# u and K tiles in turn with two u buffers, and adaLN calls of four blocks at 28 places in place of two blocks at 56

## The chip, the cores and the metric

The program runs on all eight NeuronCores of one Trainium2 chip, once on each, with no exchange between them. Every core holds the whole prompt's projections and its own 64 prompt rows and 8 decode rows for the rest. The metric is the device time of the slowest core, in microseconds (us); the median of the runs before is 1102.93.

## The reference, cut to what matters

```python
mod = (silu(c) @ w_ada + b_ada)            # 2048 x 12288: six vectors of 2048 per sequence
shift1, scale1, gate1, shift2, scale2, gate2 = split(mod)
h = LN(x) * (1 + scale1) + shift1          # needs the first third of mod
q, k, v, f_logit, u = split(h @ w_in)      # widths 1024, 1024, 1024, 8, 1024
logf = log_sigmoid(f_logit + b_f)          # cumulated: the forget gate of the attention
att = attention(q, k, v, logf)             # prompt, and decode over a paged cache
bu = einsum(u, B)                          # S5 SSM: 64 groups, 64 complex states each
h_t = lam * h_(t-1) + bu_t                 # a scan over 512 positions
ssm = glu(gelu(C h + d * u))
x = LN(alpha * x + (1 + gate1) * concat(att, ssm) @ w_o)
x = LN(alpha * x + (1 + gate2) * relu((LN(x) * (1 + scale2) + shift2) @ w_up)**2 @ w_down)
```

## The kernel before

All arithmetic is float32. A weight matrix is split on the chip into a high part and a low part (`w_high` on ScalarE, line 402; `w_low` on VectorE, line 408), and TensorE makes three fast products of them. The weights of all projections come as a stream of 354 **slots** of 128 x 1024 floats (512 KB), loaded by the SP queue in order (`w_load`). Slots 0 to 33 are the **projection stage**: 17 tiles of 128 output columns, two slots a tile, for all 520 rows (`proj_mm`: 48 matmuls a slot, lines 714 and 715, which write two PSUM banks alternately by tile). Then come q (slots 34 to 49, `q_mm`, line 832), v (50 to 65), the output projection and the feed-forward layer.

In the projection stage the tiles are u (tiles 0 to 7), the forget logits f (tile 8) and K (9 to 16). TensorE does more than these tiles there. After certain groups of six matmuls, numbered `k8` = 0 to 7 within a slot, `between(g, k8)` puts in:

- **adaLN calls** (`ada_mm`, line 436): the product of silu(c) with two blocks of 512 KB of `w_ada`, in four column strips of the array of 32 columns each. The first 64 of the 192 blocks are used before the stage; the next 112, in 56 calls, at 56 places in slots 3 to 32; the last 16 in slots 51 to 58. The POOL queue loads the blocks in order (`ada_load`, line 421) into the buffers `adr`; a block is loaded when the call that used its buffer has ended (semaphore `ada_used`). In the stage the ring has four buffers.
- **SSM pairs** (`ssm_in`, lines 915 and 916): 32 products of two SSM groups each, one in each slot from 6 on and a second one in slots 9, 14, 22 and 28, at `k8` 3 and 7. Pair n needs `ssm_take(n-1)` of ScalarE, which empties PSUM (lines 925 and 928), and that needs `tree(n-3)` of VectorE, because two buffers `bub` take turns (lines 948 to 950, twelve operations a pair). It also needs `u_rows(n)` of ScalarE (line 889) and, for every fourth pair, `u_split` of VectorE (lines 873 and 874), which takes a new u tile from `uT`.

Each engine does its work in the order written. For slot s, VectorE does `w_low(s+2)`, then what leaves PSUM (`u_out` of a u tile or `f_out`, both wait for TensorE's end of the slot), then the trees of the slot's pairs, with `u_split` after pairs 1, 5, 9 and so on. ScalarE does `w_high(s+2)`, the slot's pairs, then the copy of a K tile or its part of f (`f_act`). `f_out` (line 743 to 762) is a chain of small operations with two round trips to ScalarE.

```python
for gp in PAIRS.get(s, ()):
    tree(e, own, gp)
    if gp % 4 == 1 and gp + 3 < GP:
        u_split(e, own, (gp + 3) // 4)
```

Of the kernel before, what the change touches and what calls it, by code (L numbers as in the profile page):

```python
# [34 lines left out]
H = 8  # L35
# [26 lines left out]

UT, FT_, KT_, VT_ = range(0, 8), range(8, 9), range(9, 17), range(17, 25)
EARLY = 3
# [98 lines left out]
ADA_SLOT += [(0, 1, 2, NADR + NADR1 if n < 12 else 5)[n % 4] for n in range(PAGES)] + [n % NPG for n in range(PAGES)]  # L163
ADA_COUNT, ADA_BEFORE = ring_use(ADA_SLOT)
# [13 lines left out]
def program(nc, a, o):  # L178
    with ExitStack() as ctx:
# [18 lines left out]
        def const(name, shape, dt=F32):  # L198
# [67 lines left out]
        X0 = AD0 + AD_SIZE  # L266
        R0 = X0 + X_SIZE
        assert base + R0 + R_SIZE <= end, (R0 + R_SIZE - (end - base))

# [4 lines left out]
        raw += [at(f"rawm{i}", [P, SW], M0 + 12800 + 4096 * i) for i in range(NRAWM)]  # L274
        raw += [at(f"rawn{i}", [P, SW], R0 + 24576 + 4096 * i) for i in range(NRAWN)]
        raw += [at(f"rawp{i}", [P, SW], R0 + 57600 + 4096 * i) for i in range(NRAWP)]
# [5 lines left out]
        adr = [at(f"adr{i}", [P, 2, CW], x) for i, x in enumerate(  # L282
            [AD0 + 4096 * i for i in range(NADR)] + [R0 + 4096 * i for i in range(NADR1)] +
            [W0 + 4096 * (NRAW - 1)])]
# [13 lines left out]

        kT = at("kT", [P, H, NR_], R0)
        uT = at("uT", [P, 8, NR_], R0 + 16640)  # L300
        bub = [at(f"bub{i}", [P, 2, O0], R0 + 33280 + 3584 * i) for i in range(2)]
# [9 lines left out]
        B3 = [at(f"B3{i}", [96, 2, P], R0 + 70272 + 1024 * i, F32R) for i in range(NB3)]  # L311
        lt = [at(f"lt{i}", [H, NR_], R0 + 2080 * (5 + i)) for i in range(3)]
        qrow = at("qrow", [OWN, CW], R0 + 16640)

        pT = [at(f"pT{i}", [P, 4, P], R0 + 16640 + 2048 * i) for i in range(4)]
        vtok = [at(f"vtok{i}", [P, 4, 2 * DH], R0 + 24832 + 4096 * i) for i in range(2)]
        qpad = at("qpad", [P, H, 3, NQ], R0 + 73024)
# [6 lines left out]
        vs = at("vs", [NQ, AW], R0 + 33024)  # L324
        sc = at("sc", [P, PAST], R0)
        Dk = at("Dk", [P, 512], R0 + 12288)
        gfin = at("gfin", [P, CW], R0 + 14336)
        Cb = at("Cb", [P, GP, 2, 32], R0 + 39488)
# [12 lines left out]

        xo, g1r, rt = (at(n, [r, D], R0 + 8192 * i) for i, (n, r) in enumerate((("xo", OWN), ("g1r", OWN), ("rt", P))))
        pick = at("pick", [P, OWN], R0 + 57600 + 4096 * NRAWP)
# [383 lines left out]
        def u_out(e, c):  # L727

            proj_done(e, c)
            s0, s1 = proj_src(c)  # L730
            for i, s in enumerate((s0, s1[:, 0:256])):
                V.tensor_tensor(uT[:, 7 - c, 256 * i:256 * i + 256].rearrange("p (b t) -> p b t", t=NO),
                                s.rearrange("p (b t) -> p b t", t=NO),
                                vm8[:, 4 * i:4 * i + 4].unsqueeze(2).to_broadcast([P, 4, NO]), ALU.mult)
            V.tensor_copy(uT[:, 7 - c, SEQ:], s1[:, 256:]).then_inc(S("pj_ev"), 1)

        def f_out(e, own):
# [5 lines left out]
            V.tensor_scalar(lg[:, 0:HALF[0]], s0[0:H, :], bfc[:, 0:1], None, ALU.add)  # L743
            V.tensor_scalar(lg[:, HALF[0]:], s1[0:H, :], bfc[:, 0:1], None, ALU.add).then_inc(S("pj_ev"), 1)
            e.wait_ge(S("pj_ev"), c + 1)
            e.wait_ge(S("lf_act"), 1)
# [17 lines left out]
        def f_act(e):  # L764
            e.wait_ge(S("pj_ev"), FT_[0] + 1)
            nc.scalar.activation(lt[0][:, :], lg[:, :], ACT.Abs).then_inc(S("act_own"), 1)
            e.wait_ge(S("act_own"), 1)
            nc.scalar.activation(lt[0][:, :], lt[0][:, :], ACT.Exp, scale=-1.0).then_inc(S("lf_act"), 1)
            e.wait_ge(S("lf"), 1)
            nc.scalar.activation(lt[2][:, :], lt[1][:, :], ACT.Ln).then_inc(S("lf_act"), 1)  # L770

        def copy_out(e, c, dst):

            proj_done(e, c)
            s0, s1 = proj_src(c)
# [128 lines left out]
        def ssm_in(e, n):  # L904
# [117 lines left out]
        def glu_mm(e, hf):  # L1022
# [558 lines left out]
        def _(e):  # L1581
# [212 lines left out]
        def _(e):  # L1794
# [3 lines left out]
            def between(g, k8):  # L1798
# [79 lines left out]
        def _(e):  # L1878
# [33 lines left out]
            for s in range(EARLY, WS0 + 1):  # L1912
# [98 lines left out]
def weight_slots(w_in, w_o, w_up, w_down):  # L2011
# [89 lines left out]
```

## Time and profile before

| | us |
|---|---|
| median of three runs (1100.83 to 1113.35) | 1102.93 |
| the profiled execution, its own time | 1118.81 |
| its slowest core, core 7: span from the first to the last instruction | 1116.9 |
| core 0 of the same execution: span | 1100.7 |
| core 0: projection stage, from its start to the first q matmul | 288.7 |

The page of the profile is that of core 7. The spans of the eight cores lie between 1088.8 and 1116.9 us; between the slowest span and the time stand 1.9 us. Core 0 is the one whose span with these 1.9 us (1102.6) is next to the median, so stretches are read on core 0, and on others where the text says so. A busy share counts modelled ends of matmuls, and so the idle time with its releaser tells more than the share.

### The profile page before, as it was taken

To read this page: it belongs to the slowest core of one execution; us is meant where nothing else is said; L and a number is where in the kernel's file an instruction comes from. 1 tells how busy PE (TensorE), PEld (TensorE's weight loads), DVE (VectorE), ACT (ScalarE), POOL (GpSimd) and SP (SyncE) were. 2 spreads that over 40 slices of the span, in tenths; PEclk is the share of its full clock that TensorE was granted. 3 is DMA by queue.
4 is the path that set the end of the run, shared out by engine and by line. 5 is a ranking of instruction groups with operands and counts; after the bars stand their busy time and mean duration, and the time that the engine had idled before them with its cause. 6 is when DMAs were issued, how large, how long until landed. Compare 5 with 4: busy or idle time off the path is not lost.

```text
span 1116.9 us, 16345 instructions; the slowest of 8 cores (1088.8 to 1116.9 us)
## 1 busy us (share of the span) xinstructions
PE 1019.4 (91%) x6333; PEld 680.3 (61%) x6333; DVE 815.7 (73%) x1376; ACT 589.4 (53%) x843; POOL 150.5 (13%) x254
## 2 busy tenths in 40 slices
PE   0579999999899899989999879999999999999998
PEld 0236667777677766767787634466555556565653
DVE  7365375877897668695574458888878888888887
ACT  1132255767586555323124445367667677767672
POOL 3232212221122110111234400000000000000000
PEclk9976989999999999999899989689999999999998
DMA  9999987988678767754566999999999999999970
GB/s 264 335 331 324 317 236 267 280 291 284 215 266 289 245 239 261 243 184 158 191 213 209 314 330 332 330 335 337 328 332 333 334 331 330 336 334 330 329 293 21
DMA packets 88076, 314.17 MB, mean 281 GB/s; under 512 B 12008, under 2 KB 12472, under 8 KB 87152
## 3 DMA queue, kind: packets, MB, share of 16 engines
q1 hardware_dynamic: 54112, 191.61, 51.8%
q0 software_dynamic: 33568, 121.27, 33.4%
q8 instruction: 50, 0.82, 0.3%
q10 hardware_dynamic: 320, 0.26, 0.1%
q14 instruction: 26, 0.21, 0.1%
HBM read 311.72 MB, written 1.38 MB: 280 GB/s over the span
## 4 chain that ended last, share of the span: by engine, by line
PE 67%; DMA 18%; DVE 9%; ACT 3%; issue 2%; POOL 1%; SPq 0%; ACTq 0%; DVEq 0%; POOLq 0%
DMA adr<-ada 13%; PE psb L1345 11%; PE psb L1347 10%; PE psb L1346 10%; PE psb L714 10%; PE psb L715 9%; PE psb L436 7%; DMA rawr<-wst 4%; DVE wlo L408 4%; ACT whi L402 2%; PE psb L1416 1%; PE psb L1411 1%; PE psb L915 1%; DMA raw<-wst 1%; PE psb L1236 1%
## 5 line engine op out<-in xcount | busy, mean ns | idle before, releaser
L436 PE MATMUL psb<-adr,scT 128*32 128x512 f32 x768 | 115.4, 682 | 62.7 <-DMA adr<-ada 57.3
L408 DVE TENSOR_TENSOR wlo<-raw,whi 128x1024 fp32r<-128x1024 f32 x95 | 115.1, 1221 | 71.6 <-ACT whi L402 71.1
L421 POOL DMA_DIRECT2D adr<-ada x192 | 101.5, 533 | 403.0 <-PE psb L436 356.8
L402 ACT ACTIVATE whi<-raw 128x1024 fp32r<-128x1024 f32 x95 | 100.1, 1060 | 62.2 <-PE psb L715 29.8
L714 PE MATMUL psb<-xhi,whi 128*128 128x256 f32 x400 | 125.7, 314 | 4.0 <-DVE wlo L408 4.0
L408 DVE TENSOR_TENSOR wlo<-rawx,whi 128x1024 fp32r<-128x1024 f32 x100 | 117.9, 1221 | 11.1 <-ACT whi L402 11.0
L714 PEld LDWEIGHTS psb<-xhi,whi 128*128 128x128 f32 x400 | 76.8, 192 | 71.5 <-issue 66.9
L715 PE MATMUL psb<-xlo,whi 128*128 128x264 f32 x400 | 115.7, 289 | 0.0
L715 PE MATMUL psb<-xhi,whi 128*128 128x264 f32 x400 | 115.2, 288 | 0.0
L715 PE MATMUL psb<-xhi,wlo 128*128 128x264 f32 x400 | 114.8, 287 | 0.0
L714 PE MATMUL psb<-xhi,wlo 128*128 128x256 f32 x400 | 114.1, 285 | 0.0
L714 PE MATMUL psb<-xlo,whi 128*128 128x256 f32 x400 | 113.9, 285 | 0.0
L402 ACT ACTIVATE whi<-rawx 128x1024 fp32r<-128x1024 f32 x100 | 102.0, 1056 | 19.4 <-PE psb L1347 19.4
L1345 PE MATMUL psb<-whi,hhi 128*72 128x512 f32 x256 | 108.3, 423 | 2.2 <-DVE wlo L408 2.2
L1347 PE MATMUL psb<-wlo,hhi 128*72 128x512 f32 x256 | 108.1, 422 | 0.0
L1346 PE MATMUL psb<-whi,hlo 128*72 128x512 f32 x256 | 108.0, 422 | 0.0
L1345 PE MATMUL psb<-whi,rhi 128*72 128x512 f32 x256 | 103.8, 405 | 1.2 <-DVE wlo L408 0.2
L1347 PE MATMUL psb<-wlo,rhi 128*72 128x512 f32 x256 | 101.2, 395 | 0.0
L1346 PE MATMUL psb<-whi,rlo 128*72 128x512 f32 x256 | 101.0, 394 | 0.0
L408 DVE TENSOR_TENSOR wlo<-rawr,whi 128x1024 fp32r<-128x1024 f32 x68 | 81.1, 1222 | 19.7 <-ACT whi L402 19.7
L402 ACT ACTIVATE whi<-rawr 128x1024 fp32r<-128x1024 f32 x68 | 70.6, 1057 | 23.6 <-PE psb L1347 14.8
L948 DVE SCALAR_TENSOR_TENSOR bub<-bub,LP 128x448 f32<-128x448 f32 (+2 forms) x96 | 56.6, 590 | 29.0 <-ACT own_h L928 26.7
(322 smaller groups left out, 1926.7 us busy)
## 6 DMA issues: line engine op xcount, KB each, us to landing
adr<-ada POOLq DMA_DIRECT2D x192, 512.0 KB, 7.1
rawx<-wst SPq DMA_DIRECT2D x100, 512.0 KB, 18.6
raw<-wst SPq DMA_DIRECT2D x95, 512.0 KB, 7.5
rawr<-wst SPq DMA_DIRECT2D x68, 512.0 KB, 18.5
rawp<-wst SPq DMA_DIRECT2D x36, 512.0 KB, 18.5
rawn<-wst SPq DMA_DIRECT2D x24, 512.0 KB, 18.7
rawm<-wst SPq DMA_DIRECT2D x24, 512.0 KB, 18.3
xrow<-x SPq DMA_DIRECT2D x4, 1024.0 KB, 16.4
```

Source lines behind the costliest of these rows:

```text
L402: nc.scalar.activation(whi[W_SLOT[g]][:, :], raw[RAW_SLOT[g]][:, :], ACT.Copy).then_inc(S("w_hi"), 1)
L408: nc.vector.tensor_tensor(wlo[W_SLOT[g]][:, :], raw[RAW_SLOT[g]][:, :], whi[W_SLOT[g]][:, :].bitcast(F32), ALU.subtract).then_inc(S("w_lo" ...
L421: e.dma_start(adr[ADA_SLOT[n]][:, :, :].rearrange("p k n -> p (k n)"), a["ada"][n]).then_inc(S(f"adr{ADA_SLOT[n]}"), 16)
L436: mm = nc.tensor.matmul(ps[4][32 * j:32 * j + 32, :], scT[:, k, c0:c0 + 32], adr[ADA_SLOT[n + j // 2]][:, j % 2, :], start=k < 4 and m <= ...
L714: nc.tensor.matmul(ps[b][:, 0:HALF[0]], w, x[:, k, 0:HALF[0]], start=st, stop=en)
L715: mm = nc.tensor.matmul(ps[b + 1][:, 0:HALF[1]], w, x[:, k, HALF[0]:], start=st, stop=en)
L915: nc.tensor.matmul(ps[6 + i], B3[n % NB3][:, i, :], u3[n % 2][:, 0:SEQ], start=True, stop=True)
L948: own(V.scalar_tensor_tensor(out, ev, lr, od, ALU.mult, ALU.add))
L1236: mm = nc.tensor.matmul(ps[5][32 * j:32 * j + 2 * NQ, k * P:k * P + P], d_query(j, i), page[:, h * P:h * P + P], start=False, stop=True, s ...
L1345: nc.tensor.matmul(acc, hi[:, k, :], hw, start=first, stop=False)
L1346: nc.tensor.matmul(acc, lo[:, k, :], hw, start=False, stop=False)
L1347: return nc.tensor.matmul(acc, hi[:, k, :], lw, start=False, stop=last)
```

## The change

The 17 tiles come in another order, `uuukkufukukukukkk`: u at places 0, 1, 2, 5, 7, 9, 11 and 13, f at place 6 (slots 12 and 13 in place of 16 and 17), K at the others. `uT` keeps two u tiles in place of eight, so `u_out` waits for the `u_split` two u tiles before; `u_split` also copies the tile's last 72 columns to `uown` (one copy of all eight before). The two semaphores `uf_ev` and `kv_ev` take the place of `pj_ev`. In the room of the other six u tiles, and by moves of other tiles, the ring of adaLN blocks in the stage grows from four to seven buffers. The 56 calls stay 56, but two of them stand directly behind each other at 28 places, so that a place uses four blocks. The last call of the stage moves from slot 32, `k8` 3, to slot 31, `k8` 7. The first two blocks of the last 16 go to two ring buffers, and `v_keep` waits for their use.

```diff
-UT, FT_, KT_, VT_ = range(0, 8), range(8, 9), range(9, 17), range(17, 25)
+KINDS = "uuukkufukukukukkk"
+UT, FT_, KT_ = ([c for c, x in enumerate(KINDS) if x == y] for y in "ufk")
+VT_ = range(17, 25)
...
-    for slots, n in ((range(EARLY, Q0 - 1), 56), (range(Q1 + 1, Q1 + 9), 8)):
+    for slots, n, per in ((range(EARLY, Q0 - 1), 56, 2), (range(Q1 + 1, Q1 + 9), 8, 1)):
         places = [(g, k8) for g in slots for k8 in (1, 3, 5, 7)]
-        at += [places[i * len(places) // n] for i in range(n)]
+        at += [places[(i - i % per) * len(places) // n] for i in range(n)]
...
 ADA_SLOT = [a % (NADR + NADR1) if a < 8 * ADA1 else
-            (0, 1, 2, NADR + NADR1)[a % 4] for a in range(NADA)]
+            (NADR + NADR1, 0, 1, 2, 3, 4, 5)[(a - 8 * ADA1) % 7] if a < NADAQ else
+            (4, 5)[a - NADAQ] if a < NADAQ + 2 else (0, 1, 2, NADR + NADR1)[a % 4] for a in range(NADA)]
...
-        uT = at("uT", [P, 8, NR_], R0 + 16640)
+        uT = at("uT", [P, 2, NR_], R0 + 12224)
...
-            if NADAQ <= n < NADAQ + 4:
+            if NADAQ + 2 <= n < NADAQ + 6:
                 e.wait_ge(S("w_lo"), Q1)
...
+        def tile_out(e, c):
+
+            if c in KT_ or c in VT_:
+                e.wait_ge(S("kv_ev"), KT_.index(c) + 1 if c in KT_ else c - VT_[0] + H + 1)
+            else:
+                e.wait_ge(S("uf_ev"), sum(x in "uf" for x in KINDS[:c + 1]))
...
             if s == 0 and c > 2:
-                e.wait_ge(S("pj_ev"), c - 1)
+                tile_out(e, c - 2)
...
             s0, s1 = proj_src(c)
+            if UT.index(c) >= 2:
+                e.wait_ge(S("u_sp"), UT.index(c) - 1)
...
             if h == 0:
                 e.wait_ge(S("q_t"), 2)
+                e.wait_ge(S("ada_used"), NADAQ + 2)
...
-            own(V.tensor_copy(uhi[:, :], uT[:, 7 - k, :]))
-            V.tensor_tensor(ulo[:, :], uT[:, 7 - k, :], uhi[:, :].bitcast(F32), ALU.subtract).then_inc(S("u_sp"), 1)
+            V.tensor_copy(uown[:, 7 - k, :], uT[:, k % 2, O0:])
+            own(V.tensor_copy(uhi[:, :], uT[:, k % 2, :]))
+            V.tensor_tensor(ulo[:, :], uT[:, k % 2, :], uhi[:, :].bitcast(F32), ALU.subtract).then_inc(S("u_sp"), 1)
...
-                if (g, k8) in ADA_AT:
-                    ada_mm(e, 8 * ADA1 + 2 * ADA_AT.index((g, k8)))
+                for i in range(len(ADA_AT)):
+                    if ADA_AT[i] == (g, k8):
+                        ada_mm(e, 8 * ADA1 + 2 * i)
```

On TensorE, at the first place of the stage (slot 3, `k8` 1), between matmuls of a projection tile, before:

```order
L714 MATMUL psb<-xhi,wlo_120 128x256
L715 MATMUL psb<-xhi,wlo_120 128x264
L436 MATMUL psb<-adr_124,scT 32x512 x2
L436 MATMUL psb<-adr_125,scT 32x512 x2
L714 MATMUL psb<-xhi,whi_116 128x256
```

and after (the line numbers are those of the changed kernel):

```order
L724 MATMUL psb<-xhi,wlo_120 128x256
L725 MATMUL psb<-xhi,wlo_120 128x264
L439 MATMUL psb<-adr_135,scT 32x512 x2
L439 MATMUL psb<-adr_124,scT 32x512 x2
L439 MATMUL psb<-adr_125,scT 32x512 x2
L439 MATMUL psb<-adr_126,scT 32x512 x2
L724 MATMUL psb<-xhi,whi_116 128x256
```

Four blocks are used in a row, and the place at `k8` 3 of the same slot is gone. On VectorE, from the last operation of `f_out`: before, the tree of pair 13 (first and last of its twelve rows shown), the split of u tile 4, `w_low(20)`, the tree of pair 14, `w_low(21)`:

```order
L762 TENSOR_SCALAR nf<-lt_169 8x8
L948 SCALAR_TENSOR_TENSOR bub_155<-bub_155,LP 128x448
...
L950 SCALAR_TENSOR_TENSOR L_156<-bub_155,LP,L_156 128x28
L873 CAST uhi<-uT 128x520
L874 TENSOR_TENSOR ulo<-uT,uhi 128x520
L408 TENSOR_TENSOR wlo_122<-raw_85,whi_118 128x1024
L948 SCALAR_TENSOR_TENSOR bub_154<-bub_154,LP 128x448
...
L408 TENSOR_TENSOR wlo_120<-raw_86,whi_116 128x1024
```

and after, the tree of pair 8, `w_low(16)`, the tree of pair 9, the split of u tile 3, the tree of pair 10, `w_low(17)`:

```order
L774 TENSOR_SCALAR nf<-lt_169 8x8
L961 SCALAR_TENSOR_TENSOR bub_154<-bub_154,LP 128x448
...
L411 TENSOR_TENSOR wlo_121<-raw_85,whi_117 128x1024
L961 SCALAR_TENSOR_TENSOR bub_155<-bub_155,LP 128x448
...
L885 COPY uown<-uT 128x72
L886 CAST uhi<-uT 128x520
L887 TENSOR_TENSOR ulo<-uT,uhi 128x520
L961 SCALAR_TENSOR_TENSOR bub_154<-bub_154,LP 128x448
...
L411 TENSOR_TENSOR wlo_122<-raw_86,whi_118 128x1024
```

`f_out` has moved to slot 13, directly ahead of a slot with two pairs (slot 14); before it stood at slot 17, with one pair in each of the four slots behind it.

## Rows read from the trace of the kernel before

**Rows 1.** Spans and mean granted TensorE clock of three cores.

```profile
core 0: 1100.7 us, clock 0.951
core 2: 1088.8 us, clock 0.957
core 5: 1101.4 us, clock 0.944
```

**Rows 2.** First q matmuls by line, cores 0 and 2: durations (ns), first and last start.

```profile
L832 PE MATMUL psb<-whi,xhi x32: 387/415/496, 428.1 to 453.1; 128*72 128x512 f32 x32
L832 PE MATMUL psb<-whi,xhi x32: 388/396/457, 413.8 to 439.1; 128*72 128x512 f32 x32
```

**Rows 3.** Windows, core 0: length, busy by engine, granted clock, DMA share, GB/s.

```profile
139.40:428.10 288.70, 273.14 (x2064) 212.97 (x2065) 221.39 (x546) 180.48 (x343) 56.68 (x108) 0.97 0.80 266
158.00:165.00 7.00, 5.70 (x26) 4.06 (x27) 4.05 (x10) 4.56 (x7) 1.05 (x2) 0.51 0.75 256
407.00:411.00 4.00, 3.41 (x16) 1.78 (x17) 3.75 (x11) 1.30 (x3) 1.03 (x2) 0.57 0.54 219
620.00:700.00 80.00, 74.24 (x536) 42.51 (x536) 58.46 (x77) 40.35 (x52) 10.10 (x14) 0.94 1.01 326
```

**Rows 4.** Waits of TensorE, core 0, projection stage: us in total, times, longest.

```profile
PE psb L436 <- DMA adr<-ada: 12.4, 12, 3.3
PE psb L714 <- DVE wlo L408: 3.0, 1, 3.0
```

**Rows 5.** The same on core 5.

```profile
PE psb L436 <- DMA adr<-ada: 10.6, 11, 3.6
```

**Rows 6.** Timeline of TensorE, core 0, around one call: start, us.

```profile
190.32 0.28 PE L715 MATMUL psb<-xhi,wlo 128*128 128x264 f32 x1
190.53 1.06 PE L436 MATMUL psb<-adr,scT 128*32 128x512 f32 x8
...
191.75 0.29 PE L715 MATMUL psb<-xhi,whi 128*128 128x264 f32 x1
191.87 0.29 PE L714 MATMUL psb<-xlo,whi 128*128 128x256 f32 x1
```

**Rows 7.** The same, two calls in a row, ahead of the stage.

```profile
110.52 1.92 PE L436 MATMUL psb<-adr,scT 128*32 128x512 f32 x16
```

**Rows 8.** Page, DMA issues: count, KB each, median us from issue to landing.

```profile
adr<-ada POOLq DMA_DIRECT2D x192, 512.0 KB, 7.1
```

**Rows 9.** Timeline of VectorE, core 0, from the end of the f tile.

```profile
282.06 0.47 DVE L743 TENSOR_SCALAR lg<-psb,bfc 8x256 f32<-8x256 f32 x1 [4.55 <-PE psb L715]
...
295.44 0.67 DVE L948 SCALAR_TENSOR_TENSOR bub<-bub,LP 128x448 f32<-128x448 f32 x1
...
300.27 0.42 DVE L873 CAST uhi<-uT 128x520 fp32r<-128x520 f32 x1
...
301.34 1.22 DVE L408 TENSOR_TENSOR wlo<-raw,whi 128x1024 fp32r<-128x1024 f32 x1
```

**Rows 10.** Timeline of ScalarE, core 0, the same stretch.

```profile
288.36 0.89 ACT L925 ACTIVATE bub<-psb 128x896 f32<-128x896 f32 x1
289.16 0.30 ACT L928 ACTIVATE own_h<-psb 128x64 f32<-128x64 f32 x2
301.46 1.28 ACT L889 ACTIVATE u<-uhi 32x520 fp32r<-32x520 f32 x2 [12.00 <-DVE ulo L874]
...
306.47 0.33 ACT L928 ACTIVATE own_h<-psb 128x64 f32<-128x64 f32 x2
```

**Rows 11.** Timeline of TensorE, core 0: start of slot 20.

```profile
302.70 0.36 PE L714 MATMUL psb<-xhi,whi 128*128 128x256 f32 x1 [3.03 <-DVE wlo L408]
```

**Rows 12.** The same: first matmuls of pairs 11 (slot 15) and 12 (slot 16).

```profile
258.04 0.40 PE L915 MATMUL psb<-u,B 96*128 96x512 f32 x1
266.77 0.39 PE L915 MATMUL psb<-u,B 96*128 96x512 f32 x1
```

More of the change, by code:

```diff
@@ L160 @@
 ADA_SLOT = [a % (NADR + NADR1) if a < 8 * ADA1 else
-            (0, 1, 2, NADR + NADR1)[a % 4] for a in range(NADA)]
+            (NADR + NADR1, 0, 1, 2, 3, 4, 5)[(a - 8 * ADA1) % 7] if a < NADAQ else
+            (4, 5)[a - NADAQ] if a < NADAQ + 2 else (0, 1, 2, NADR + NADR1)[a % 4] for a in range(NADA)]
 NPG, NPGX = 13, 10
-ADA_SLOT += [(0, 1, 2, NADR + NADR1 if n < 12 else 5)[n % 4] for n in range(PAGES)] + [n % NPG for n in range(PAGES)]
+ADA_SLOT += [(0, 1, 2, NADR + NADR1 if n < 12 else NADR + 6)[n % 4] for n in range(PAGES)] + [n % NPG for n in range(PAGES)]
 ADA_COUNT, ADA_BEFORE = ring_use(ADA_SLOT)
@@ L266, in program @@
         X0 = AD0 + AD_SIZE
-        R0 = X0 + X_SIZE
+        R0 = X0 + X_SIZE + 64
         assert base + R0 + R_SIZE <= end, (R0 + R_SIZE - (end - base))
@@ L274, in program @@
         raw += [at(f"rawm{i}", [P, SW], M0 + 12800 + 4096 * i) for i in range(NRAWM)]
-        raw += [at(f"rawn{i}", [P, SW], R0 + 24576 + 4096 * i) for i in range(NRAWN)]
+        raw += [at(f"rawn{i}", [P, SW], R0 + 8192 + 4096 * i) for i in range(NRAWN)]
         raw += [at(f"rawp{i}", [P, SW], R0 + 57600 + 4096 * i) for i in range(NRAWP)]
@@ L282, in program @@
         adr = [at(f"adr{i}", [P, 2, CW], x) for i, x in enumerate(
-            [AD0 + 4096 * i for i in range(NADR)] + [R0 + 4096 * i for i in range(NADR1)] +
+            [AD0 + 4096 * i for i in range(NADR)] + [R0 - (64, 0)[i > 2] + 4096 * i for i in range(NADR1)] +
             [W0 + 4096 * (NRAW - 1)])]
@@ L311, in program @@
         B3 = [at(f"B3{i}", [96, 2, P], R0 + 70272 + 1024 * i, F32R) for i in range(NB3)]
[L312 to L316, printed above, removed]
+        lt = [at(f"lt{i}", [H, NR_], R0 + 16384 + 2080 * (5 + i)) for i in range(3)]
+        qrow = at("qrow", [OWN, CW], R0)
+        pT = [at(f"pT{i}", [P, 4, P], R0 + 2048 * i) for i in range(4)]
+        vtok = [at(f"vtok{i}", [P, 4, 2 * DH], R0 + 8192 + 4096 * i) for i in range(2)]
         qpad = at("qpad", [P, H, 3, NQ], R0 + 73024)
@@ L324, in program @@
         vs = at("vs", [NQ, AW], R0 + 33024)
-        sc = at("sc", [P, PAST], R0)
-        Dk = at("Dk", [P, 512], R0 + 12288)
-        gfin = at("gfin", [P, CW], R0 + 14336)
+        sc = at("sc", [P, PAST], R0 + 16384)
+        Dk = at("Dk", [P, 512], R0 + 28672)
+        gfin = at("gfin", [P, CW], R0 + 30720)
         Cb = at("Cb", [P, GP, 2, 32], R0 + 39488)
@@ L340, in program @@
         assert M0 - X0 + 8192 + 13824 + 2304 <= X_SIZE
-        xo, g1r, rt = (at(n, [r, D], R0 + 8192 * i) for i, (n, r) in enumerate((("xo", OWN), ("g1r", OWN), ("rt", P))))
+        xo, g1r, rt = (at(n, [r, D], R0 + 8192 * i) for n, r, i in (("xo", OWN, 0), ("g1r", OWN, 2), ("rt", P, 3)))
         pick = at("pick", [P, OWN], R0 + 57600 + 4096 * NRAWP)
@@ L743, in f_out @@
             V.tensor_scalar(lg[:, 0:HALF[0]], s0[0:H, :], bfc[:, 0:1], None, ALU.add)
-            V.tensor_scalar(lg[:, HALF[0]:], s1[0:H, :], bfc[:, 0:1], None, ALU.add).then_inc(S("pj_ev"), 1)
-            e.wait_ge(S("pj_ev"), c + 1)
+            V.tensor_scalar(lg[:, HALF[0]:], s1[0:H, :], bfc[:, 0:1], None, ALU.add).then_inc(S("uf_ev"), 1)
+            tile_out(e, c)
             e.wait_ge(S("lf_act"), 1)
@@ L764, in f_act @@
         def f_act(e):
-            e.wait_ge(S("pj_ev"), FT_[0] + 1)
+            tile_out(e, FT_[0])
             nc.scalar.activation(lt[0][:, :], lg[:, :], ACT.Abs).then_inc(S("act_own"), 1)
@@ L776, in copy_out @@
             nc.scalar.activation(dst[:, 0:HALF[0]], s0, ACT.Copy)
-            nc.scalar.activation(dst[:, HALF[0]:], s1, ACT.Copy).then_inc(S("pj_ev"), 1)
+            nc.scalar.activation(dst[:, HALF[0]:], s1, ACT.Copy).then_inc(S("kv_ev"), 1)
         def k_out(e, c):
-            if c - KT_[0] >= 5:
+            if KT_.index(c) >= 5:
                 e.wait_ge(S("lf"), 2)
-            copy_out(e, c, kT[:, c - KT_[0], :])
+            copy_out(e, c, kT[:, KT_.index(c), :])
         def v_out(e, c):
@@ L792, in v_turn @@
         def v_turn(e, h):
-            e.wait_ge(S("pj_ev"), VT_[h] + 1)
+            tile_out(e, VT_[h])
             if h >= 1:
@@ L823, in q_mm @@
             g0 = (Q0, Q0 + 8)[n]
-            e.wait_ge(S("pj_ev"), KT_[-1] + n)
+            tile_out(e, KT_[-1] + n - 1)
             for s in range(8):
@@ L841, in q_row @@
             if n == 0:
-                e.wait_ge(S("u_sp"), 8)
-                e.wait_ge(S("u_own"), 1)
+                e.wait_ge(S("ada_used"), NADAQ)
             else:
@@ L866, in u_split @@
         def u_split(e, own, k):
-            e.wait_ge(S("pj_ev"), k + 1)
+            tile_out(e, UT[k])
             if k == 0:
@@ L908, in ssm_in @@
             if n == 0:
-                e.wait_ge(S("pj_ev"), 3)
+                tile_out(e, 2)
                 e.wait_ge(S("ada_m"), ADA1)
@@ L1011, in ssm_y @@
             e.wait_ge(S("scan"), 2)
-            e.wait_ge(S("pj_ev"), VT_[-1])
+            tile_out(e, VT_[-2])
             for k in range(8):
@@ L1028, in glu_mm @@
             else:
-                e.wait_ge(S("pj_ev"), VT_[-1] + 1)
+                tile_out(e, VT_[-1])
             for k4 in range(4):
@@ L1079, in keep_warm @@
         def keep_warm(e, n):
-            e.wait_ge(S("pj_ev"), VT_[-1])
+            tile_out(e, VT_[-2])
             for _ in range(n):
@@ L1090, in p_scores @@
                 e.wait_ge(S("ada_m"), ADA1)
-                e.wait_ge(S("pj_ev"), KT_[-1] + 1)
+                tile_out(e, KT_[-1])
             else:
@@ L1596, in _ @@
                 if g == Q1 + 4:
-                    e.wait_ge(S("pj_ev"), KT_[-1] + 1)
+                    tile_out(e, KT_[-1])
                     e.dma_start(o["k"], kT[:, :, O0:]).then_inc(S("k_out"), 16)
@@ L1927, in _ @@
                         u_split(e, own, (gp + 3) // 4)
-                if s == tile_slot(KT_[0], 1):
-                    V.tensor_copy(uown[:, :, :], uT[:, :, O0:]).then_inc(S("u_own"), 1)
                 if s == Q1:
@@ L2015, in weight_slots @@
     f[:, 0:H] = w_in[:, 3 * AW:3 * AW + H]
-    tiles = [tile(w_in[:, 3 * AW + H + P * c:3 * AW + H + P * c + P]) for c in range(7, -1, -1)] + [tile(f)]
-    tiles += [tile(w_in[:, AW + P * c:AW + P * c + P]) for c in range(8)]
+    tiles = [tile(f)] * len(KINDS)
+    for i in range(8):
+        tiles[UT[i]] = tile(w_in[:, 3 * AW + H + P * (7 - i):3 * AW + H + P * (7 - i) + P])
+        tiles[KT_[i]] = tile(w_in[:, AW + P * i:AW + P * i + P])
     out = [tiles[c][s:s + 1] for c, s in TILES]
```

6 lines of the change are left out of this document (3 added, 3 removed).

## The prediction

> **What bounds the kernel now.** I read the windows by stage first. In the projection stage of core 0 TensorE has work in 273.1 of 288.7 us at a granted clock of 0.97, while the DMA engines are busy to 0.80 at 266 GB/s [rows 3]. So TensorE's own work is most of the stage, and what is idle has names in the table of waits: 12.4 us in 12 waits for adaLN blocks and one wait of 3.0 us for a low weight part, 15.4 together [rows 4]. Two stretches behind such waits ran at about half clock, 7 us at 0.51 and 4 us at 0.57 [rows 3]: they cost 0.49 x 7 = 3.4 and 0.43 x 4 = 1.7 us, 5.1 in all. The stage is thus some 268 us of work and 20.5 us of waiting and what follows from it.
>
> From 620 us on the DMA engines are full (1.01, 326 GB/s [rows 3]). That does not hide a gain in the stage, because the loads behind it start on events behind it. The cores show this: core 2 reaches the first q matmul at 413.8, core 0 at 428.1 [rows 2], 14.3 us apart, and their spans are 1088.8 and 1100.7 [rows 1], 675.0 and 672.6 us later. What the stage gains, the end gains, to within some 3 us.
>
> **Two calls in a row.** A single call pushes two projection matmuls from 0.24 us apart (two steps of 0.12) to 1.43, from 190.32 to 191.75 [rows 6], so it costs 1.19 us. A second call right behind the first lengthens the busy stretch from 1.06 [rows 6] to 1.92 us [rows 7] and costs 0.86. Each of 28 places saves 1.19 - 0.86 = 0.33 us, 28 x 0.33 = **9.2 us**, all of it on TensorE's own path. The same number of matmuls stays.
>
> One part of this has a rule. The Trainium skill, TensorEngine Tiling (Array Packing), section Tiling Modes, says that a change of the tiling mode drains TensorE, and a change of tile does not. By it a place would save one way into the four-strip mode and one way out. The starts show 0.21 in place of 0.12 on the way in [rows 6], and if the way out costs as much the rule makes 28 x 0.18 = 5.0 us of the 9.2, and the time 4 us longer. The rows decide here, since the second call's own price is measured.
>
> **The ring of seven.** With four buffers, two blocks are asked for when the call that used their buffers has ended, and must be there two calls later. The distance of two SSM pairs, 8.73 us, holds two calls [rows 12]; less the call's own 1.1 that leaves some 7.6 us, and the median landing is 7.1 us [rows 8], so some come late. With seven, three blocks of the next four are there already. Only the first of each new four is urgent. It is asked for some 1.2 us into a place and used in the second half of the next, about 8.4 + 1.0 us after the place's start: 8.2 us for one block, ahead of the queue of its own burst; the other three have another 8.4 us. I keep 1.5 of the 12.4 us, for the full DMA queue at the stage's start: **-10.9 us**. The bounds are all 12.4 gone and, if bursts of four land late, none. The two slow stretches of clock go with the waits: **-5.1 us**, 0 if the waits stay. The load itself is the same 76.8 MB in less time, 282 GB/s over 272 us, under the 326 that the tail shows [rows 3].
>
> **The f tile in slot 13.** This is what the change pays. In the order written, VectorE runs the chain of `f_out` ahead of the slot's tree. Let T be the end of f's second slot. Before, the chain runs from T = 282.06 to 295.44, 13.4 us; the tree takes 4.8, to 300.27; the split of the next u tile 1.1; and the low part of slot 20 ends 301.34 + 1.22 = T + 20.5 [rows 9]. TensorE came to slot 20 at T + 17.6 and waited 3.0 us [rows 11]. Trees and pairs had slack: four slots with one pair each.
>
> After, slot 14 follows with two pairs. Pair 10 (at `k8` 7) is reached at about T + 6.4 (two groups of four times six matmuls of 0.12, a pair of 0.6) and needs `ssm_take(9)`; ScalarE's first take behind its part of f ended at T + 7.4 [rows 10]: wait 1.0. Then pair 10, a double call of 1.19 + 0.86 = 2.05 and four groups: pair 11 is reached at T + 12.9. It needs `ssm_take(10)`, and that needs tree 8, which ends at T + 18.2 as the tree behind f does now [rows 9]; a take lasts 1.1 [rows 10]. TensorE waits from T + 12.9 to T + 19.4, **6.5 us**. Pair 12 follows 8.4 us later (8.73 [rows 12] less 0.33), at T + 27.8. VectorE: `w_low(16)` 1.1, tree 9 4.8, the split with its new copy 1.3 (0.2 is an estimate for 72 columns), to T + 25.4. From the end of the split to the end of the next take ScalarE needed 5.5 us (301.34 [rows 9] to 306.80 [rows 10], with `u_rows`, the B rows and a `w_high` between): T + 30.9, a wait of **3.1 us**. In sum 1.0 + 6.5 + 3.1 = 10.6 in place of 3.0: **+7.6 us**. Bounds: 0 if ScalarE and VectorE find their slack elsewhere, +10 if a wait more follows. After waits of this length the clock fell, as at 158 us [rows 3]; the first fall runs into the second wait and costs nothing, the second costs 1.7 as at 407: **+1.7 us**, at least 0.
>
> **What costs nothing.** The seven further copies to `uown` add about 1.2 us on VectorE over 24 slots, where it is busy 221 of 288.7 us [rows 3]. The wait of `u_out` for the split two u tiles before is on VectorE's own earlier work. K copies on ScalarE from slot 7 on wait for the end of a slot, but the next writer of these banks comes a slot later. `v_keep` waits for a call of slot 51 that TensorE has done two slots before. On the SP queue the load of slot 36 waits for the last call of the stage, which now comes half a slot earlier. On the POOL queue two blocks move ahead; what is behind them waits for later events. Moved buffers cost nothing.
>
> **The sum.** Core 0: -9.2 - 10.9 - 5.1 + 7.6 + 1.7 = -15.9, so 1100.7 becomes 1084.8, with 1.9 around it 1086.7 against 1102.6 now. That 1102.6 stands 0.3 under the median. The slowest core decides, and one that waits less gains less: core 5 waits 10.6 us [rows 5], some 2 less, and was as long as core 0 [rows 1]. I forecast **1088 us**.
>
> **Rivals.**
> First, the f chain costs no more than its 3.0 us. For it: the waits of TensorE name no SSM pair now. Against: no double slot follows f now. Without the 7.6 and the 1.7 the forecast is 1079.
> Second, the bursts: four blocks asked for at once share the DMA engines with the weights, and a place that needs four blocks waits as long as two places did. Then 10.9 + 5.1 stay and f's price comes on top of the 9.2 saved: 1102.9 - 9.2 + 9.3 = 1103, no change. For it: the engines are busy to 0.80 already [rows 3]. Against: 282 GB/s are under 326, and three blocks lie ready.
> Third, slower: VectorE becomes the bound at the other double slots too. u tiles now leave PSUM at the ends of slots 19, 23 and 27, and VectorE stands still until then; the tree of slot 27 then ends 6 us behind that slot (1.2 for the copy, 4.8), the split in slot 28 at 13.4, the take behind it 18.8 after slot 27, and TensorE comes to pair 28 at about 20.6. If VectorE is more than 1.8 us later than this, TensorE waits there, and as slots 9 and 22 are built the same, three more stalls like the 9.6 us of the two long waits give 1088 + 29 = 1117. For it: VectorE is busy to 0.77. Against: 1.8 us of margin, and no f chain there.
>
> **How the numbers follow.** Forecast 0.50, first rival 0.22, second 0.17, third 0.11. A measurement of this kernel can tell about 1% from no change, 11 us. The forecast's own range is 1080 to 1096, so some 0.40 of its 0.50 lie under 1091.9, and the first rival all: faster 0.62. Same: 0.10 and 0.16 of the second, 0.26. Slower: 0.11 and a remnant, 0.12. The range reaches from all waits gone with a cheap f (1102.9 - 9.2 - 12.4 - 5.1 = 1076) to the second rival: 1076 to 1103.
>
> **What would show it.** In the trace after: busy stretches of 1.92 us for two calls, 28 of them; hardly any wait for `adr` in the stage; a wait of TensorE at pair 11 of some 6 us for ScalarE's take, with tree 8 behind the f chain, and one of 3 us at pair 12; the first q matmul near 412 on core 0; and the same 673 us from there to the end. The prediction is wrong if waits for blocks stay, if pairs 11 and 12 don't wait, or if the tail does not move with the stage.

## The result and the profile after

The changed kernel takes 1104.34 us (median; 1096.52 to 1174.17), the kernel before 1110.77 in the same comparison. The ratio of the two is **0.9937, 95% interval 0.9918 to 0.9957**: 0.63% faster, where 1088 of 1102.93 had meant 1.35%. Executions in which one die ran at a lower clock count in the medians and not in the ratios, and the cores 2 and 3 of the profile of the single calls below are left out of its stage for the same reason. The time lies 1.3 us above the forecast's range; but both kernels were slower in this comparison than the 1102.93 that the forecast started from, and the ratio makes 1096.0 of that, inside the range and 8 us above the forecast. Run once more beside the later experiments, the changed kernel gave 0.9912 (0.9878 to 0.9946), where 0.992 to 0.996 was expected.

Spans and clock of the cores, after (for [rows 1]):

```profile
core 0: 1082.1 us, clock 0.955
core 2: 1094.1 us, clock 0.951
core 5: 1091.6 us, clock 0.936
```

The first q matmuls of cores 0 and 2, after (for [rows 2]):

```profile
L845 PE MATMUL psb<-whi,xhi x32: 389/397/496, 405.8 to 430.3; 128*72 128x512 f32 x32
L845 PE MATMUL psb<-whi,xhi x32: 389/398/495, 409.4 to 435.5; 128*72 128x512 f32 x32
```

Core 0 reaches q at 405.8 where it was 428.1, and its stage, which began at 134.9, is 270.9 us long where it was 288.7. (The other 4.5 us by which q comes earlier lie ahead of the stage, which begins at 135 to 140 us on the cores of both kernels.) The stage of core 0 gained more than was forecast. But core 2 now needs 1094.1 - 409.4 = 684.7 us from there to the end, where it was 675.0. The mean over the eight cores tells the same: the stage went from 284.5 to 271.8 us, the rest from 675.4 to 679.9. In both profiles, and in no other, the granted clock is 0.81 for parts of this rest, on six and on eight of the cores. On cores 0 to 3, where that lasts at most 31 us in either profile, the rest went from 672.8 to 679.0, and to 676.7 in the repetition, which has no such stretch.

Waits of TensorE in the stage of core 0, after (for [rows 4]; total, times, longest):

```profile
PE psb L928 <- ACT own_h L941: 7.4, 2, 6.2
PE psb L439 <- DMA adr<-ada: 2.0, 2, 1.2
```

The waits for blocks fell from 12.4 us to 2.0, the wait for a low weight part is gone, and ScalarE's take behind the f tile is the new one. Two calls in a row (there are 28 such stretches in the stage, as forecast), the two waits behind f and the pair after them, on TensorE's timeline (for [rows 7] and [rows 11, 12]):

```profile
217.47 1.92 PE L439 MATMUL psb<-adr,scT 128*32 128x512 f32 x16
...
237.13 0.47 PE L928 MATMUL psb<-u,B 96*128 96x512 f32 x1 [1.14 <-ACT own_h L941]
...
249.13 0.76 PE L928 MATMUL psb<-u,B 96*128 96x512 f32 x1 [6.23 <-ACT own_h L941]
...
260.60 0.40 PE L928 MATMUL psb<-u,B 96*128 96x512 f32 x1
```

These are pairs 10, 11 and 12. f's second slot ended at 229.58 and the take that pair 11 needs waited for VectorE's tree until 247.84, 18.3 us later (for [rows 9, 10]):

```profile
229.58 0.47 DVE L755 TENSOR_SCALAR lg<-psb,bfc 8x256 f32<-8x256 f32 x1 [4.27 <-PE psb L725]
...
242.96 0.67 DVE L961 SCALAR_TENSOR_TENSOR bub<-bub,LP 128x448 f32<-128x448 f32 x1
```

```profile
247.84 0.92 ACT L938 ACTIVATE bub<-psb 128x896 f32<-128x896 f32 x1 [7.75 <-DVE L L963]
```

Windows of core 0, after: the stage, a stretch that begins within the long wait, and a stretch in the v stage (for [rows 3]; the last three columns are granted clock, DMA share, GB/s):

```profile
134.90:405.80 270.90, 261.50 (x2066) 213.58 (x2066) 221.50 (x554) 180.79 (x343) 55.89 (x107) 0.98 0.85 286
245.30:255.50 10.20, 6.37 (x27) 6.21 (x28) 9.74 (x26) 1.77 (x4) 0.00 (x0) 0.50 0.27 104
474.00:480.80 6.80, 5.49 (x24) 3.60 (x24) 6.08 (x12) 1.73 (x3) 0.87 (x2) 0.50 0.08 18
```

The half clock at 158 and 407 is gone; a stretch of 10.2 us at 0.50 came with the long wait behind f, and one of 6.8 us at 474, which the prediction did not have. This one begins near the end of a wait that also stood in the kernel before, when the p scores are turned. Here it is on core 0, before and then after:

```profile
PE psb L1128 <- ACT pb L1115: 3.1, 1, 3.1
```

```profile
PE psb L1141 <- ACT pb L1128: 5.3, 1, 5.3
```

Over the cores this wait was 0 to 3.2 us and is now 4.7 to 8.2 (4.0 to 7.0 in the repetition). Followed upstream, ScalarE's `pb` waits for `p_max` (`pmx`), and that stands in VectorE's order behind the scan chain, which starts behind `w_low(52)`. On core 0, after, from `w_low(52)` to `pb`:

```profile
440.58 1.23 DVE L411 TENSOR_TENSOR wlo<-raw,whi 128x1024 fp32r<-128x1024 f32 x1 [7.80 <-ACT whi L405]
...
473.75 0.69 DVE L1120 TENSOR_REDUCE pmx<-psb 128x1 f32<-128x512 f32 x1
...
474.48 0.69 ACT L1128 ACTIVATE pb<-psb,pmx 128x512 f32<-128x512 f32 x1 [8.81 <-DVE pmx L1120]
```

`w_low(52)` waited 7.80 us for its high part, 3.39 before: the weights of slot 52 come late. The queues around them, before: GpSimd's issues of blocks 176 to 179, SP's issue of the load of slot 52, ScalarE's first use of it.

```profile
452.21 0.53 POOL L421 DMA_DIRECT2D adr<-ada  x1 [41.18 <-DVE wlo L408]
...
453.64 0.33 SPq L393 DMA_DIRECT2D raw<-wst  x1
...
455.39 0.53 POOL L421 DMA_DIRECT2D adr<-ada  x1 [2.65 <-issue]
456.23 1.05 POOL L421 DMA_DIRECT2D adr<-ada  x2 [0.31 <-issue]
...
459.10 1.06 ACT L402 ACTIVATE whi<-raw 128x1024 fp32r<-128x1024 f32 x1 [3.08 <-DMA raw<-wst]
```

And after, with blocks 178 to 181, since 176 and 177 are loaded ahead of the q stage now:

```profile
429.24 0.53 POOL L424 DMA_DIRECT2D adr<-ada  x1 [32.46 <-DVE wlo L411]
430.06 1.57 POOL L424 DMA_DIRECT2D adr<-ada  x3 [0.30 <-issue]
...
431.58 0.33 SPq L396 DMA_DIRECT2D raw<-wst  x1
...
439.49 1.06 ACT L405 ACTIVATE whi<-raw 128x1024 fp32r<-128x1024 f32 x1 [7.48 <-DMA raw<-wst]
```

Before, one block was issued ahead of the weights, and the next 1.75 us behind them. After, four stand ahead on core 0; on the other cores it is two or three, and the rest follow at most 0.8 us behind the load. From issue to use the load took 5.5 us, now 7.9. Over the cores it lands 5.3 us after its issue before (mean; 4.6 to 6.4), 8.0 after (6.8 to 10.0).

What held three blocks back before is the gap between the issues of 176 and 177 (452.21 and 455.39 above). These two blocks are 3.0 us or more apart on every core of all twelve profiles; in the changed kernel too, but there at 393.23 and 396.25 on core 0, far ahead of slot 52. The four blocks that are let loose now have no such gap among them. What makes the gap is not shown.

### The profile page after: what moved, and what is told of

It reads as the page before. It is cut to its first block, busy times and chain, and to the rows that moved or that the text cites. A ratio compares the mean times of both kernels' runs of the same rounds, so it can differ in the third digit from the quotient of the medians.

```text
span 1097.3 us, 16359 instructions; the slowest of 8 cores (1081.8 to 1097.3 us)
## 1 busy us (share of the span) xinstructions
PE 1011.0 (92%) x6333; PEld 685.0 (62%) x6333; DVE 815.6 (74%) x1383; ACT 588.2 (54%) x843; POOL 151.3 (14%) x254
## 4 chain that ended last, share of the span: by engine, by line
PE 73%; DMA 12%; DVE 10%; ACT 3%; issue 2%; POOL 0%; ACTq 0%; DVEq 0%; POOLq 0%
PE psb L1358 11%; PE psb L724 11%; PE psb L1360 11%; PE psb L1359 11%; PE psb L725 10%; DMA adr<-ada 9%; PE psb L439 6%; DVE wlo L411 4%; DMA pg<-cv,idx 2%; ACT whi L405 2%; PE psb L1429 2%; PE psb L928 2%; PE psb L1424 1%; DMA raw<-wst 1%; PE psb L1249 1%
## 5 line engine op out<-in xcount | busy, mean ns | idle before, releaser
L439 PE MATMUL psb<-adr,scT 128*32 128x512 f32 x768 | 109.9, 677 | 48.6 <-DMA adr<-ada 43.4
L724 PE MATMUL psb<-xhi,whi 128*128 128x256 f32 x400 | 122.9, 307 | 0.0
L411 DVE TENSOR_TENSOR wlo<-rawr,whi 128x1024 fp32r<-128x1024 f32 x68 | 81.1, 1222 | 18.5 <-ACT whi L405 18.3
L439 PEld LDWEIGHTS psb<-adr,scT 128*32 128x32 f32 x768 | 19.5, 114 | 96.3 <-issue 78.7
```

The costliest lines, as they stand in the source:

```text
L411: nc.vector.tensor_tensor(wlo[W_SLOT[g]][:, :], raw[RAW_SLOT[g]][:, :], whi[W_SLOT[g]][:, :].bitcast(F32), ALU.subtract).then_inc(S("w_lo" ...
L439: mm = nc.tensor.matmul(ps[4][32 * j:32 * j + 32, :], scT[:, k, c0:c0 + 32], adr[ADA_SLOT[n + j // 2]][:, j % 2, :], start=k < 4 and m <= ...
L724: nc.tensor.matmul(ps[b][:, 0:HALF[0]], w, x[:, k, 0:HALF[0]], start=st, stop=en)
```

## The experiments

All are edits of the changed kernel. The ratio is to the kernel before on the same chip; "stage" is the projection stage, "rest" the way from the first q matmul to the end, "load" the time from issue to landing of the weights of slot 52, each the mean over the cores of one profiled execution. The stage is counted from slot 3 on, as in the 288.7 us of the kernel before.

| kernel | ratio, 95% interval | stage | rest | load |
|---|---|---|---|---|
| before | 1 | 284.5 | 675.4 | 5.3 |
| changed | 0.9937 (0.9918 to 0.9957) | 271.8 | 679.9 | 8.0 |
| changed, again | 0.9912 (0.9878 to 0.9946) | 270.9 | 677.5 | 7.1 |
| blocks 178 to 181 later | 0.9857 (0.9822 to 0.9892) | 271.1 | 672.4 | 3.9 |
| f as tile 8 | 0.9876 (0.9828 to 0.9923) | 266.0 | 679.3 | 7.2 |
| second pair in slot 18 | 0.9827 (0.9779 to 0.9876) | 265.2 | 679.3 | 7.8 |
| single calls | 1.0020 (0.9965 to 1.0074) | 278.5 | 680.7 | 8.1 |
| later, and pair in slot 18 | 0.9809 (0.9768 to 0.9849) | 264.4 | 673.1 | 4.3 |
| ring of four | 1.0284 (1.0241 to 1.0327) | 311.8 | 678.3 | 7.0 |
| later, and f in pieces | 0.9772 (0.9736 to 0.9807) | 262.3 | 673.6 | 3.6 |
| 176 and 177 back | 0.9868 (0.9843 to 0.9893) | 271.0 | 673.3 | 5.2 |
| half of them later | 0.9895 (0.9868 to 0.9922) | 271.6 | 677.0 | 6.8 |

**Blocks 178 to 181 later.**

```diff
-                e.wait_ge(S("w_lo"), Q1)
+                e.wait_ge(S("w_lo"), Q1 + 2)
```

> The four adaLN blocks 178 to 181 are released by the low part of slot 51 in place of slot 49, behind the weight load of slot 52. Theory: the way from the first q matmul to the end grew by 4.5 us in the mean of the cores because these four blocks now stand in front of the weight load of slot 52, which takes 6.8 to 10.0 us to land where it took 4.5 to 5.4, and VectorE's scan chain, which sets the end of the p scores, starts that much later. Then the load lands in about 5 us again, TensorE's wait at the turns of p shrinks by 2.5 to 5 us, the slow stretch of clock of 6.8 us behind it goes on most cores, and the ratio to the kernel before is 0.988 to 0.990, the way to the end about 675 us. Rival: the longer way has another cause (the clock behind a busier stage, or a chain that starts elsewhere); then the load lands sooner and the ratio stays at 0.993 to 0.995. A loss is possible if the blocks now come late to slots 52 and 53: then TensorE waits there for adr.

On core 0 the weights go first and the blocks follow:

```profile
433.90 0.33 SPq L396 DMA_DIRECT2D raw<-wst  x1
...
435.44 0.53 POOL L424 DMA_DIRECT2D adr<-ada  x1 [36.44 <-DVE wlo L411]
436.27 1.57 POOL L424 DMA_DIRECT2D adr<-ada  x3 [0.30 <-issue]
...
437.17 1.06 ACT L405 ACTIVATE whi<-raw 128x1024 fp32r<-128x1024 f32 x1 [2.80 <-DMA raw<-wst]
```

The load is used 3.3 us after its issue. The wait at the turns of p is 1.4 us here (1.4 to 3.1 over the cores), and no core has a slow stretch behind it. The stage did not move, the rest is 5.1 us shorter than in the second profile of the changed kernel and 7.5 shorter than in the first. The theory holds, and the ratio is below its 0.988: the load is faster than in the kernel before, too.

**176 and 177 back.** The same cause from the other side, by undoing a part of the change:

```diff
-            (4, 5)[a - NADAQ] if a < NADAQ + 2 else (0, 1, 2, NADR + NADR1)[a % 4] for a in range(NADA)]
+            (0, 1, 2, NADR + NADR1)[a % 4] for a in range(NADA)]
...
-            if NADAQ + 2 <= n < NADAQ + 6:
+            if NADAQ <= n < NADAQ + 4:
```

> Of the change only this is undone: blocks 176 and 177 again go with the late ring of four, so the low part of slot 49 releases 176 to 179 in place of 178 to 181. Theory: loading 176 and 177 early is what put four blocks in front of the weight load of slot 52; undone, its landing takes 4.5 to 5.5 us again (one block in front, the next 3 us behind it, as in the kernel before), the way from the first q matmul to the end falls from 677 to 680 to about 675 us and the ratio from 0.991 to 0.994 to 0.987 to 0.990. Rival: four blocks are released by the same event either way, only others; then the landing stays at 6.8 to 10 us and the ratio at 0.991 to 0.994.

Core 0, first GpSimd's issues on the timeline, then TensorE's waits in the v stage:

```profile
432.57 0.53 POOL L424 DMA_DIRECT2D adr<-ada  x1 [45.84 <-DVE wlo L411]
435.66 0.53 POOL L424 DMA_DIRECT2D adr<-ada  x1 [2.56 <-DVE wlo L411]
```

```profile
PE psb L439 <- DMA adr<-ada: 1.6, 1, 1.6
PE psb L1141 <- ACT pb L1128: 1.3, 1, 1.3
```

The gap of 3 us behind block 176 stands here again, the load takes 5.2 us, the rest 673.3, the ratio is 0.9868. With its tail as it was, the changed kernel is where the forecast had it (1088 of 1102.93 is 0.9865), though by terms of the stage that missed on both sides, as told below. Block 177 is late by 1.6 us in slot 51, which the early load had been good for.

**Half of them later.**

```diff
-                e.wait_ge(S("w_lo"), Q1)
+                e.wait_ge(S("w_lo"), Q1 if n < NADAQ + 4 else Q1 + 2)
```

> In the changed kernel blocks 178 and 179 stay released by the low part of slot 49, 180 and 181 by that of slot 51. Theory: each block in front of the weight load of slot 52 costs it 1 to 1.5 us, so with two in place of four it lands 4.5 to 6.5 us after its issue, TensorE's wait at the turns of p is 3 to 5 us, and the way to the end 674 to 677 us, between the two other kernels; ratio 0.986 to 0.991. Rival: any block in front of it costs the whole delay, as the load then waits for the queue; then it stays at 678 us and 0.991 to 0.994.

Ratio, wait (4.8 us in the mean) and rest lie in the theory's bounds, the rest at their end; the landing, 6.8, is above them. With no block ahead of it the load takes 3.6 to 4.3 us, with one 5.2 and 5.3, with two 6.8 and with four let loose at once 7.0 to 8.1, each in the mean of the cores. The first two cost 1.3 and 1.6 us and the others less. This run by itself does not part theory and rival: its rest is that of the changed kernel's second profile (677.5) to within 0.5 us, and its interval reaches into the rival's bounds. That one block does not cost the whole delay is shown by the run before it (673.3).

**f as tile 8, and the second pair in slot 18.** Two ways to take the double slot from behind the f chain:

```diff
-KINDS = "uuukkufukukukukkk"
+KINDS = "uuukkukufukukukkk"
```

> The f tile is tile 8 (slots 16 and 17) in place of tile 6 (slots 12 and 13); all u tiles stay, K takes tile 6. Theory: f's stall of 7.4 to 8.1 us is long because the double slot 14 follows the f chain; behind slots 16 and 17 four slots with one pair each follow, so TensorE waits about 3 us, once, the slow stretch of clock behind it (3.4 to 5.1 us) goes, and the stage falls from 271.8 to 264 to 267 us in the mean of the cores; ratio to the kernel before 0.986 to 0.990. Rival: the stall is the price of the f chain wherever it stands, since u tiles in turn leave VectorE no slack; stage 270 to 273 and ratio 0.993 to 0.995.

```diff
-for _g in list(range(2 * EARLY, Q0)) + [9, 14, 22, 28]:
+for _g in list(range(2 * EARLY, Q0)) + [9, 18, 22, 28]:
```

> The second SSM pair of slot 14 goes to slot 18; f stays in slots 12 and 13. Theory as for f at tile 8: no double slot stands right behind the f chain, so the longest wait for ScalarE's take falls from 6.3 to 3 us or less, and the stage to 264 to 267 us; ratio 0.986 to 0.990. Rival: VectorE's backlog behind f is 18 us of work whatever follows, and the wait only moves to a later pair with the same 7 us; stage 270 to 273, ratio 0.993 to 0.995.

Core 0, waits of TensorE in the stage, first f as tile 8, then the pair in slot 18:

```profile
PE psb L724 <- DVE wlo L411: 4.1, 1, 4.1
```

```profile
PE psb L724 <- DVE wlo L411: 2.7, 1, 2.7
PE psb L439 <- DMA adr<-ada: 2.5, 2, 1.6
PE psb L928 <- ACT own_h L941: 0.4, 1, 0.4
```

The long wait turns into one of the old kind, for a low weight part, as in the kernel before [rows 4, 11]. The stage falls by 5 to 6.6 us, as expected, and the ratio with it (that of the pair in slot 18 below the expected 0.986, which its interval holds), though the rest stays at 679.3. The slow stretch behind f, which was expected to go with f as tile 8, does not: 3.4 us at 0.50 are left there on all eight cores, and with the pair in slot 18 3.4 to 6.8 us on six. The double slot set the size of f's stall.

**Single calls.**

```diff
-    for slots, n, per in ((range(EARLY, Q0 - 1), 56, 2), (range(Q1 + 1, Q1 + 9), 8, 1)):
+    for slots, n, per in ((range(EARLY, Q0 - 1), 56, 1), (range(Q1 + 1, Q1 + 9), 8, 1)):
```

> The adaLN calls stand at 56 places of two blocks as before, everything else (ring of seven, order of tiles) as changed. Theory: a merged place saves 0.33 us of TensorE's time, so the stage grows by 28 x 0.33 = 9.2 us, to 281 in the mean, and the ratio to the kernel before is 1.001 to 1.003. Rival 1: only the change of mode counts, 5.0 us: stage 277, ratio 0.998. Rival 2: the ring alone brought the gain and the merging nothing, or single calls wait less for their blocks: stage 272, ratio 0.994 or under.

The ratio is that of the theory, but its interval holds the first rival's 0.998 too, and the stage lies between the two. It is 278.5 us, 7.1 more than the 271.4 of the changed kernel's two profiles, while waits for blocks (1.5 us in the changed kernel, in the mean) are gone, and three of the six cores wait 1.5 to 1.9 us for `uT` (0.8 in the mean). Set these aside, and merging is worth 7.1 + 1.5 - 0.8 = 7.8 us, 0.28 a place.

**Ring of four.**

```diff
-            (NADR + NADR1, 0, 1, 2, 3, 4, 5)[(a - 8 * ADA1) % 7] if a < NADAQ else
+            (NADR + NADR1, 0, 1, 2)[(a - 8 * ADA1) % 4] if a < NADAQ else
```

> The late adaLN blocks go round four buffers as before, the calls of four blocks at 28 places stay. Theory: it is the three further buffers that take the waits away. With four, all blocks of a place are asked for within 2 us of the place before, 8.4 us ahead, and a burst of four takes longer to land than the median of 7.1 us of a pair: a wait of 1 to 3 us at most places, stage 290 to 330 us, ratio 1.01 to 1.05. Rival: merged calls alone give the time for the loads, and the ring counts for nothing: waits as in the changed kernel, stage 272, ratio 0.992 to 0.996.

```profile
PE psb L439 <- DMA adr<-ada: 29.3, 18, 3.5
```

These are core 0's waits for blocks in the stage: 18, 29.3 us in all; those behind f are as in the changed kernel. The granted clock is 0.50 in eight stretches of it, and the stage is 40 us longer in the mean. Merged calls need the three further buffers; without them the bursts of the prediction's second rival come late, and cost more than it said.

**Later, and the pair in slot 18.** Both edits together.

> Blocks 178 to 181 released by the low part of slot 51, and the second pair of slot 14 moved to slot 18. Theory: the two effects lie in different stages and add: stage 265 us, from there to the end 673 us, ratio 0.974 to 0.980. Rival: the slowest core is then set by something else, and the second fix brings less than half of what it brought alone: 0.981 to 0.985.

Stage and rest add as expected (264.4 and 673.1). The ratio, 0.9809, falls between what theory and rival expected, and its interval holds both. Beside the changed kernel's 0.9912 on the same chip it is 1.0% less.

**Later, and f in pieces.** The release of blocks 178 to 181 is the later one; of f's chain the operations stay, their place changes:

```diff
+                for x, y in ((1, 0), (2, 3), (3, 4), (4, 5), (5, 6), (6, 7)):
+                    if s == tile_slot(FT_[0], 1) + y:
+                        f_piece(e, own, x)
...
+                if s == tile_slot(FT_[0], 1) + 1:
+                    f_ln(e)
```

> On the kernel with the later release of blocks 178 to 181: VectorE's f chain is cut in six pieces, which stand behind the trees of slots 13 and 16 to 20 (the step of ScalarE for the logarithm at the end of slot 14); tile 6 and the double slot 14 stay. Theory: the stall is VectorE's backlog from a chain of 13.4 us in one piece, where each slot leaves it some 2 us; in pieces it is hidden. Then the waits of 7.4 us for ScalarE's take go, the slow stretch of clock of 6.8 to 10.2 us behind them (3.4 to 5.1 us) too, the stage is 259 to 263 us and the ratio 0.973 to 0.979. Rival: VectorE is short of time over the whole stage, and the same work gives the same sum of waits at later slots: stage 268 to 272, ratio 0.984 to 0.987.

Core 0, waits of TensorE in the stage, and the stage's window:

```profile
PE psb L939 <- ACT own_h L952: 1.0, 1, 1.0
PE psb L439 <- DMA adr<-ada: 0.6, 2, 0.4
```

```profile
136.70:399.60 262.90, 261.18 (x2064) 211.87 (x2065) 221.65 (x554) 180.28 (x343) 55.85 (x107) 0.99 0.92 293
```

VectorE is as busy as in the changed kernel (221.65 and 221.50 us), TensorE waits 1.6 us in all, and no slow stretch follows f on any core. Against the later blocks alone the stage is 271.1 - 262.3 = 8.8 us shorter. That is f's price in one piece, wait and clock together. At **0.9772** this is the fastest kernel of the study, 1.4% below the changed one on the same chip (0.9772 / 0.9912 = 0.986).

## Why the prediction was wrong

The **step that failed** is the pass-through: "What the stage gains, the end gains, to within some 3 us", and in the list of signs "the same 673 us from there to the end". The rest took 4.5 us longer in the mean of the cores, and 2.1 in the repetition; on cores 0 to 3 it was 3.8, 10.3, 9.7 and 0.7 longer. Against the run in which only the early load of 176 and 177 is undone, which ran without stretches at 0.81 as the repetition did, it is 677.5 - 673.3 = 4.2. The pass-through was read off two cores that ran the same program in the same order, and says nothing of a program that issues other transfers there. The prediction did look at the two blocks that move ahead on GpSimd's queue and wrote that "what is behind them waits for later events". The event is the same one, `w_lo` reaching 50; what changed is which blocks it lets loose, and so how many are issued around the load of slot 52: one and then a gap of 3 us before, four without a gap after. Undone (176 and 177 back), the rest is 673.3 us. Of the table's kernels in which the event lets loose four blocks at once none is under 677, of those with none ahead of the load no one is over 674. Over the 72 cores of nine traces (all but those of the kernel before, of the changed kernel's first run and of the single calls), each microsecond by which `w_low(52)` comes later, counted from the first q matmul, goes with 1.75 us more in the rest (correlation 0.79). That it is more than one for one may be the clock, which falls with the longer wait; this was not tested apart.

The Trainium skill, DMA: Bandwidth & Descriptors, section Issuing engines are not separate DMA queues, says that transfers issued from SP, ScalarE and GpSimd run on the same 16 DMA engines and interleave. The traces agree: the load on SP's queue takes 3.6 to 4.3 us with none of GpSimd's blocks ahead of it and 7.0 to 8.1 with four let loose around it.

The other steps:

- **Two calls in a row**: 9.2 us forecast, 7.8 worked out from the single calls' run (0.28 a place for 0.33). The 5.0 that the prediction drew from the Trainium skill, TensorEngine Tiling (Array Packing), section Tiling Modes, counts the change of mode alone and is less than this run shows.
- **Ring of seven**: 10.9 us forecast, 12.4 - 2.0 = 10.4 on core 0; with merged calls and the ring of four the stage takes 40 us more. The slow clock behind these waits, at 158 and 407 us, went as forecast, 5.1.
- **f in slot 13**: the waits were forecast as 1.0, 6.5 and 3.1. The first two came, at 1.14 and 6.23. Of the third there is nothing on core 0 and at most 0.9 us on the others. The take that it was for ended at 260.2, T + 30.6 (T is 229.58 here), where T + 30.9 was forecast; but TensorE itself was slow then, and pair 12 came 11.5 us behind pair 11 (260.60 and 249.13) where 8.4 was forecast. So the half clock of 10.2 us cost 3.1 where 1.7 was forecast, and took the place of the wait. Together that is 10.5 us on core 0 for a forecast of 10.6 + 1.7; over a chain in pieces f costs 8.8 in the mean.
- **The stage**: forecast 15.9 us less on core 0, measured 288.7 - 270.9 = 17.8; in the mean of the cores 12.7, and 13.6 in the repetition. On core 0 this was near, in part by luck. The terms above make 7.8 + 10.4 + 5.1 - (10.5 - 3.0) = 15.8. The rest is mostly a third slow stretch of the kernel before that the prediction did not list: at the stage's start, from 139.4 to 144.3, TensorE was busy for all 4.90 us at 0.50, by estimate some 2.4 lost. After, core 0 has none there, but cores 1, 2, 4, 5 and 6 have, so its going is not the change's.
- **Rivals**: bursts that keep the waits did not come (2.0 us of 12.4 left), nor did VectorE as the bound at slots 9, 22 and 28 (no waits there). f without a price did not come either: with merged calls and the ring of seven it still costs the 8.8 us.

The gain was thus made in the stage and in part given back in the v stage. Of the difference between 0.9865 and 0.9937, 7.9 us, the early load of 176 and 177 accounts for 0.9937 - 0.9868 or, by the repetition, 0.9912 - 0.9868: 7.6 or 4.9 us. What is left is within the intervals.

## What to carry to other kernels

A gain in one stage reaches the end only if the transfers first issued behind it still land as early relative to it: list what each event releases, on every queue, before and after, and look which load on the longest chain they now stand in front of. A load made early to be out of the way can let its neighbours move up into a worse place, as blocks 178 to 181 did here. And a serial chain on an engine with a little slack in every slot cost most here in one piece right ahead of a double load; cut into pieces it left a wait of 1.0 us.

## What the runs showed of the hardware

The load of slot 52, half a megabyte on SP's queue, landed after 3.2 us at the earliest and 10.5 at the latest over the cores of the twelve profiles, and what GpSimd's queue issued around it goes with most of that: 3.2 to 5.8 us with none of its blocks ahead, 4.4 to 6.4 with one, 5.3 to 8.8 with two, 5.5 to 10.5 with four let loose. What makes the spread within each of these groups is not shown.

At the wait at the turns of p TensorE's clock fell to 0.50, the lower of its two levels (1.2 of 2.4 GHz), for 3.4 to 10.2 us, on all 56 cores of the seven profiles with two or four blocks let loose (waits of 3.3 to 8.2 us), and on 14 of the 40 cores of the five others (0 to 3.8 us). The stretch began between 4.8 us before the end of the wait and 1.6 us behind it. In the stretch at 474 us that is shown above TensorE was busy for 5.49 us at half speed: some 2.7 us lost by this estimate, half as much again as the wait of 5.3.
